# Token load split and moved, wave copies ahead of high parts, and five mirrored halves from two rounded products

**Trace summary.** One profiled execution on the slowest core, in us unless ns is written; L12 is line 12 of the kernel. 1 busy time (PEld: TensorE's weight loads), 2 busy tenths in 40 slices (PEclk: granted clock), 3 DMA queues, 4 the chain that ended last, 5 costly groups with the idle time before them and its releaser, 6 DMA issues.

```text
span 1440.8 us, 22196 instructions
## 1 busy us (share of the span) xinstructions
PE 1408.3 (98%) x8324; PEld 1148.5 (80%) x8324; DVE 506.7 (35%) x726; ACT 503.5 (35%) x712; POOL 782.9 (54%) x1034
## 2 busy tenths in 40 slices
PE   7999999999999999999999999999999999999997
PEld 5668888888888788888888867878788888888887
DVE  5576322222004832222200368975444222221003
ACT  5344333333214332322211467335434222232122
POOL 1484645545555755455555578563556554554553
PEclk9999999999999999999999999999999999999999
DMA  9964333332322323223322222200133233223221
GB/s 366 406 248 133 116 119 100 102 98 92 102 90 72 117 88 102 101 87 102 102 90 100 73 98 66 75 16 3 60 103 117 87 102 102 87 98 103 91 73 59
DMA packets 45238, 156.51 MB, mean 109 GB/s; under 512 B 5276, under 2 KB 8188, under 8 KB 45052
## 3 DMA queue, kind: packets, MB, share of 16 engines
q1 hardware_dynamic: 45180, 155.68, 31.8%
HBM read 153.56 MB, written 2.10 MB: 108 GB/s over the span
## 4 chain that ended last, share of the span: by engine, by line
PE 81%; DVE 8%; ACT 3%; DMA 3%; issue 3%; POOL 2%; SPq 1%; DVEq 0%; POOLq 0%; ACTq 0%
PE ps L1892 25%; PE ps L1894 25%; PE ps L1893 25%; POOL w_lo L607 2%; DVE tri_p L1301 1%; DMA raw<-weight_units 1%; DMA xT<-tokens_by_channel 1%; DVE tri_x L1301 1%; PE ps L2428 1%; DMA wm_early<-mod_units 1%; ACT w_hi L815 1%; DVE mid_sq L1304 1%; DVE act_lo L1304 1%; PE ps L2484 1%; DVE rAR L1304 0%
## 5 line engine op out<-in xcount | busy, mean ns | idle before, releaser
L607 POOL TENSOR_TENSOR w_lo<-raw,w_hi 128x256 fp32r<-128x256 f32 x932 | 691.7, 775 | 562.3 <-ACT w_hi L815 562.0
L1892 PE MATMUL ps<-act_hi,w_hi 128*128 128x512 f32 x1264 | 496.6, 393 | 2.8 <-DVE act_lo L1304 2.0
L1894 PE MATMUL ps<-act_hi,w_lo 128*128 128x512 f32 x1264 | 492.0, 389 | 0.0
L1893 PE MATMUL ps<-act_lo,w_hi 128*128 128x512 f32 x1264 | 491.9, 389 | 0.0
L815 ACT ACTIVATE w_hi<-raw 128x1024 fp32r<-128x1024 f32 x233 | 244.8, 1054 | 422.7 <-PE ps L1894 386.5
L1892 PEld LDWEIGHTS ps<-act_hi,w_hi 128*128 128x128 f32 x1264 | 237.3, 188 | 58.9 <-issue 5.2
L1894 PEld LDWEIGHTS ps<-act_hi,w_lo 128*128 128x128 f32 x1264 | 237.3, 188 | 49.8
L1893 PEld LDWEIGHTS ps<-act_lo,w_hi 128*128 128x128 f32 x1264 | 237.3, 188 | 49.7 <-issue 1.4
L1892 PE MATMUL ps<-hid_hi,w_hi 128*128 (+2 forms) x568 | 214.6, 378 | 0.0
L1893 PE MATMUL ps<-hid_lo,w_hi 128*128 (+2 forms) x568 | 214.1, 377 | 0.0
L1894 PE MATMUL ps<-hid_hi,w_lo 128*128 (+2 forms) x568 | 214.1, 377 | 0.0
(11 more groups left out here) (330 smaller groups left out, 1076.7 us busy)
## 6 DMA issues: line engine op xcount, KB each, us to landing
raw<-weight_units SPq DMA_DIRECT2D x233, 512.0 KB, 3.4
wm_mid<-mod_units SPq DMA_DIRECT2D x14, 512.0 KB, 14.7
wm_ring<-mod_units SPq DMA_DIRECT2D x9, 512.0 KB, 14.6
wm_early<-mod_units SPq DMA_DIRECT2D x8, 512.0 KB, 10.0
wm_late<-mod_units SPq DMA_DIRECT2D x8, 512.0 KB, 5.1
x_tok<-tokens SPq DMA_DIRECT2D x4, 512.0 KB, 5.7
wm_first<-mod_units SPq DMA_DIRECT2D x4, 512.0 KB, 11.3
wm_w<-mod_units SPq DMA_DIRECT2D x4, 512.0 KB, 16.5
```

Source lines behind the costliest of these rows:

```text
L607: ins = nc.gpsimd.tensor_tensor(w_lo[:, slot, c], raw[:, slot, c], w_hi[:, slot, c].bitcast(f32), SUB)
L1892: nc.tensor.matmul(o, wh, xh, start=start, stop=False, **check)
L1893: nc.tensor.matmul(o, wh, xl, start=False, stop=False, **check)
L1894: return nc.tensor.matmul(o, wl, xh, start=False, stop=stop, **check)
```

**Old kernel.**

| | before |
|---|---|
| time, median of 3 | 1442.32 us |
| profiled execution: time, span | 1442.63 us, 1440.8 us |
| PE busy | 1408.3 us (98%) |
| POOL busy | 782.9 us (54%) |
| DVE busy | 506.7 us (35%) |
| ACT busy | 503.5 us (35%) |
| HBM read | 153.56 MB |

**Reference program.**

```python
def fourier_mix(a, w_out):
    B, L, D = a.shape
    ag = a.reshape(B, L, FNET_GROUPS, FNET_GROUP_DIM).astype(jnp.float32)
    f = jnp.fft.fft2(ag, axes=(1, 3), norm="ortho").real
    return f.astype(a.dtype).reshape(B, L, D) @ w_out
...
    sh1, sc1, gt1, sh2, sc2, gt2 = ada_params(c, w_mod[i], b_mod[i])
    a_lat = modulate(h_lat, g_norm_mix[i], sh1, sc1)
    y_lat = fourier_mix(a_lat, w_fnet_out[j])
    h_lat = h_lat + gt1 * y_lat
    h_lat = h_lat + gt2 * conv_ffn(modulate(h_lat, g_norm_ffn[i], sh2, sc2),
                                   w_ffn_up[i], w_ffn_conv[i], b_ffn_conv[i], w_ffn_down[i])
```

**Patch.** The token load into `xT` is cut in two: tiles 0 and 1 (on the first buffer of `wm_early`) are loaded as soon as that buffer's last row has been read, tiles 2 to 7 behind the fourth further unit. The constants are loaded one unit earlier. In ScalarE's loop the copy of the next waves and the square come ahead of the high part. For the five units 3 to 7 the mirrored half is no longer one fp32 product of `raw`: ScalarE rounds the second half into `w_hi`, VectorE writes the rest into `w_lo`, and TensorE makes two rounded products into the same bank. `w_hi` and `w_lo` are written again after the fold. Channel product 2 and the rows behind it change places with the first mirrored product. One square sum on VectorE moves behind the loop.

```diff
--- before.py
+++ after.py
@@ -344,6 +344,10 @@
         def dc_column(y):
             return y.rearrange("p (m f) -> p m f", f=NY)[:, :, NY - 1]
 
+        def second_half(tile, u):
+
+            return tile[:, u % RING, :].rearrange("p (g h n) -> p h g n", g=GROUPS, h=2)[:, 1, :, :]
+
         def waves(y, m, f):
 
             return y.rearrange("p (m r h j) -> p m h r j", r=2, h=2, j=P)[:, m, f, :, :]
@@ -371,6 +375,7 @@
         mod_blocks = view("mod_blocks", [P, ROW_COLS], o_acc)
         mirror = view("mirror", [P, P], o_acc + 4 * ROW_COLS)
         edge_col = view("edge_col", [P, SB], o_acc + 4 * (ROW_COLS + P))
+        mirror_r = view("mirror_r", [P, P], o_acc + 4 * (ROW_COLS + P + SB), f32r)
         mod_acc3 = view("mod_acc3", [P, D], o_hid + 4 * (FT * T + 7 * D))
         junk = view("junk", [P, D], o_hid + 4 * FT * T + 4 * TT_ * (D + NY))
 
@@ -524,8 +529,8 @@
                 if i == KT - 1:
                     load_unit(0)
                 if i == 2 * KT - 3:
+                    sp.dma_start(const[:, :], a_const).then_inc(sem("loaded_once"), 16)
                     load_unit(U_FNET)
-            sp.dma_start(const[:, :], a_const).then_inc(sem("loaded_once"), 16)
             load_unit(U_FNET + 1)
             load_unit(U_FNET + 2)
             sp.wait_ge(sem("opened"), 3)
@@ -537,11 +542,14 @@
             load_unit(U_FNET + 3)
             load_some(2 * KT + 4, 3)
             sp.wait_ge(sem("seq_mm"), KT)
-            load_some(3 * KT - 1, 4)
+            load_some(3 * KT - 1, 1)
+            sp.wait_ge(sem("wm_rows"), rows_through(2 * KT - 1))
+            sp.dma_start(xT[:, 0:2, :], a_xt[:, 0:2, :]).then_inc(sem("loaded_x0"), 16)
+            load_some(3 * KT, 2)
             sp.wait_ge(sem("wm_rows"), rows_through(2 * KT + 2))
-            sp.dma_start(xT[:, :, :], a_xt).then_inc(sem("loaded_once"), 16)
             load_unit(U_FNET + 4)
-            load_some(3 * KT + 3, 3)
+            sp.dma_start(xT[:, 2:KT, :], a_xt[:, 2:KT, :]).then_inc(sem("loaded_once"), 16)
+            load_some(3 * KT + 2, 4)
             load_unit(U_FNET + 5)
             load_some(3 * KT + 6, 2)
             load_unit(U_FNET + 6)
@@ -907,12 +915,19 @@
             def x0_square(m):
                 squares(sem("x_new"), sem("x_sq"), m, sumsq[:, :] if m == 0 else sq_buf[:, m, :])
 
+            def half_high(u):
+                after(raw_full[u % RING], 16 * (u // RING + 1))
+                after(unit_used, u - RING + 1)
+                nc.scalar.activation(second_half(w_hi, u), second_half(raw, u), ACT.Copy).then_inc(sem("half_hi"), 1)
+
+            q_out(0)
             for m in range(KT):
-                q_out(m)
-                if m:
-                    x0_square(m - 1)
+                if m + AHEAD < KT:
+                    half_high(U_FNET + m + AHEAD)
+                if m + 1 < KT:
+                    q_out(m + 1)
+                x0_square(m)
                 high_n(U_FNET + m + AHEAD)
-            x0_square(KT - 1)
 
             def root(which):
 
@@ -1352,6 +1367,11 @@
                 chain(nc.vector.tensor_copy(mirror[:, 0:1], ident[:, 0:1]))
                 chain(nc.vector.tensor_copy(mirror[:, 1:P], ident[:, 1:P][:, ::-1]), "edge_set")
 
+            def half_low(u):
+
+                after(sem("half_hi"), u - U_FNET - AHEAD + 1)
+                tt(second_half(w_lo, u), second_half(raw, u), second_half(w_hi, u).bitcast(f32), SUB, "half_lo")
+
             def unit_fold(u):
 
                 after(sem("mirrored"), u - U_FNET + 1)
@@ -1444,8 +1464,9 @@
             stt(edge[:, 0:NP - 1], edge[:, 0:NP - 1].bitcast(f32), edge_mask[:, 2:3], edge_part[:, 0:NP - 1], MUL, ADD)
             tt(f_lo[:, :, 0], ps[:, EDGE_BANK, DC_FIRST:DC_FIRST + GROUPS], f_hi[:, :, 0].bitcast(f32), SUB, "y_lo")
             unit_fold(U_FNET + 2)
+            chain(nc.vector.tensor_copy(mirror_r[:, :], mirror[:, :]))
             mod_out(GT1)
-            after(sem("loaded_once"), 2 * 16)
+            after(sem("loaded_x0"), 2 * 16)
 
             def x0_sum(m):
                 after(sem("x0_sum"), m - 1)
@@ -1453,11 +1474,14 @@
                 nc.vector.tensor_tensor(sumsq[:, :], sumsq[:, :], sq_buf[:, m, :], ADD).then_inc(sem("x0_sum"), 1)
 
             for m in range(KT):
+                if m + AHEAD < KT:
+                    half_low(U_FNET + m + AHEAD)
+                if m == 2:
+                    after(sem("loaded_once"), 2 * 16)
                 x0_new(m)
                 if m + AHEAD < KT:
                     unit_fold(U_FNET + m + AHEAD)
-                if m == KT - 2:
-                    x0_sum(KT - 3)
+            x0_sum(KT - 3)
             x0_sum(KT - 2)
             mod_out(SH2)
             after(sem("y_sd"), 1)
@@ -1985,17 +2009,20 @@
                     after(sem("y_lo"), KT)
                 else:
                     after(sem("units_folded"), m)
-                second = raw[:, u % RING, :].rearrange("p (g h n) -> p h g n", g=GROUPS, h=2)[:, 1, :, :]
-                nc.tensor.matmul(ps[:, MIRROR_BANK, :], mirror[:, :], second, start=True, stop=True).then_inc(sem("mirrored"), 1)
+                if m < AHEAD:
+                    nc.tensor.matmul(ps[:, MIRROR_BANK, :], mirror[:, :], second_half(raw, u), start=True, stop=True).then_inc(sem("mirrored"), 1)
+                else:
+                    after(sem("half_lo"), m - AHEAD + 1)
+                    nc.tensor.matmul(ps[:, MIRROR_BANK, :], mirror_r[:, :], second_half(w_hi, u), start=True, stop=False)
+                    nc.tensor.matmul(ps[:, MIRROR_BANK, :], mirror_r[:, :], second_half(w_lo, u), start=False, stop=True).then_inc(sem("mirrored"), 1)
 
             channel(0)
             rows_of(SH1, (4, 5))
             channel(1)
             rows_of(SH1, (6, 7))
+            channel(2)
             mirror_rows(0)
-            rows_of(GT1, (0,))
-            channel(2)
-            rows_of(GT1, (1, 2))
+            rows_of(GT1, (0, 1, 2))
             channel(3)
             mirror_rows(1)
             rows_of(GT1, (3,))
```

**Estimate beforehand.** A closed VectorE-ScalarE chain was taken to bound the Fourier stage: 2.4 us gained by the first fold, 4.5 lost in four rounds, 0.4 perhaps gained by channel products, 0.2 lost at the tail; net about +1.9, likeliest 1444.2 us, range 1441.0 to 1447.0.

**Effect.** About level: a run takes 0.23% more time than it did.

The changed kernel took 1446.04 us, the median of 12 runs (1445.11 to 1448.17), against 1442.57 us for the kernel before in 12 runs beside it. The ratio is 1.0023, with a 95% interval of 1.0015 to 1.003. That is 3.5 us slower. The profiled execution after, 1446.63 us, is one of the slower of its twelve, 0.6 us above their median, and lies 4.0 us above the one before.

A forecast was written before the change was run, and what follows sets the result against it.

The forecast's parts named there:

- What bounds the stage: Fourier stage: a closed chain between VectorE and ScalarE sets the pace, not TensorE; a round takes 5.22 us, 5.25 with the release.
- The load: Split token load: first two tiles before 57 us, most of VectorE's 5.29 us wait gone, first fold ends 2.4 us sooner.
- the earlier channel products: Channel products moved ahead of the first mirrored product: may give 0.4 us.
- The longer round: Fourier rounds: 5.25 us becomes 6.7, or about 6.4; four rounds before the last fold, each 1.1 us longer, +4.5 us.
- The rest: VectorE, ahead of the token sum: the half's rest adds 1.15 us to each round's chain.
- The half copy: ScalarE, behind the high part: the half copy adds 0.62 us to each round's chain, as the square of 512 columns took.
- The wave copy: ScalarE: the new order takes the wave copy, 0.36 us, off each round's chain.
- The tail: Behind the last fold: a second square sum costs about 0.2 us; the dense stages keep their length.
- the strongest way to a clearly slower kernel: TensorE idles over 2 us every round; if its last waves and levels run at the 0.61 clock, the time is 1446.5 us.

**Why the kernel became 3.5 us slower, and what the prediction made of it.**

**The cause.** The mirrored halves from two rounded products made the kernel slower, because the half's copy on ScalarE and its rest on VectorE came to stand in the closed chain that paces the Fourier stage. In the kernel before, a round ran: token sum and fold on VectorE, high part on ScalarE, wave copy on ScalarE, next token sum, 5.28 us. After the change it ran: token sum, fold, high part, half copy, rest, next token sum, 6.42 us. TensorE, to whom the products gave back some 0.3 us a unit (from the start of the mirrored work to the start of the second wave product behind it are 0.66 us after, 63.62 to 64.28, and 0.98 us before, 70.98 to 71.96), waited for the rest of every one of the five units, 6.2 us in all. With only the half products taken out of the change the kernel took 1438.07 us, 8.0 less than with them. Between the two profiled executions the FFN's first product moved by 8.3 us: 0.96 us of that lies at the first fold, 5.86 in the four rounds and 1.51 behind the last fold. With the half products alone added to the kernel before it took 1448.05 us, 5.5 more. This outweighed the gain of the moved loads, 3.2 us by themselves.

**The forecast.** It said 1444.2 us, 1.9 us slower, with a change within 0.2% as the likeliest outcome (0.59) and a loss beyond that at 0.32. Measured were 3.5 us, 0.23%, so the direction was right, and the outcome that had been given 0.32 came.

**What bounds the stage: right.** The prediction said that a chain between VectorE and ScalarE sets the pace and not TensorE or the loads. The moved loads alone took the first token sum 3.5 us and the last fold 3.0 us forward, kept the round at 5.28 us and brought the kernel to 1439.38 us, although DMA moved about 410 GB/s up to 80 us. The limit of TensorE lies close below: without the half products the round fell to 5.06 us, and there the fold waited 1.2 us for TensorE.

**The load: right.** A gain of 2.4 us by the end of the first fold, and 0.4 from the earlier channel products, was forecast; 3.1 us were measured (64.12 to 61.02 us). 0.4 us of that came since the last operation of the first token sum took 0.75 and not 1.15 us, GpSimd having all but ended. How much the channel products gave was not isolated: the stretch ahead of the token sums ended between 53.06 and 54.37 us in the five profiled executions with moved loads, and 53.06 and 54.19 came from code that was the same up to there.

**The longer round: right in size, in part by luck.** 6.4 to 6.7 us was forecast for the round and 6.42 measured, 4.56 us for the four rounds against a forecast of 4.5. The parts differ. The rest took 0.73 and not 1.15 us in four of five rounds, and 1.13 in the first. The forecast came down from 6.7 to about 6.4 by letting the last operation of the token sum run free of GpSimd, 0.75 instead of 1.15 us; that gives 6.3, and the opposite happened: it took 1.31 us beside GpSimd. Two errors of opposite sign nearly cancelled. The half copy took 0.61 us, as estimated from the square of the same width.

**The wave copy: right.** It was said to leave the chain, and it did, but with the half products present this was worth nothing by itself: the round is 6.42 us with the old order of the copies as well. So the sum took its 0.36 us off rightly, but it was the half's rest that hid the copy and not the new order. Without the half products the rounds shorten from 5.28 to 5.06 us.

**The tail: mis-sized.** The prediction gave 0.2 us, the price of a second square sum, for everything behind the last fold. From its end to the FFN's first product there were 18.34 us before and 20.57 after, 2.2 us more. In the profiled execution 1.5 of that is TensorE's clock: after an idle of 1.78 us ahead of the last waves the granted clock was 0.57 in 92 to 96 us, so mostly at 1.2 and not at 2.4 GHz, and waves and levels took 4.71 instead of 3.19 us. This was named as the strongest way to a clearly slower kernel, priced at 1446.5 us, which is 2.3 us above the forecast, and left out of the sum. Its condition was put too high: TensorE was to idle over 2 us in every round, and it idled 0.6, 1.0 and three times 1.5 us. The other 0.7 us: both square sums on VectorE now stand behind the last token sum and take 2.2 instead of 1.1 us, the last token sum took 0.3 us longer, and a wait of 0.7 us for GpSimd's sum ahead of it is gone. The other executions bear this split out. Where the square sum stays in the loop the tail is 18.36 us (the moved loads alone) and 18.37 us (the half products alone); where it is moved and the clock stays at 1.00 it is 19.06 us (no half products), 19.20 (TensorE kept busy) and 19.04 (the rest behind the token sum).

The sum is then -3.1 us for the first fold, +4.56 for the rounds and +2.2 for the tail, together 3.7 us, which is the delay of the FFN's first product, beside 3.5 us in the times. The forecast was 1.9.

**What stays open.** That the clock is on the path was shown in one execution: with TensorE kept busy ahead of the last waves they took 3.19 us and the tail was 1.4 us shorter, but the median fell by only 0.7 us, to 1445.37, which is not clear of noise. With the half products alone the last waves waited 1.76 us at the same place and the clock stayed at 1.00. So an idle of this length does not bring the fall every time, and how often it does in the changed kernel was not measured. The start of the Fourier stage, too, moves by up to about 1 us from one execution to the next, so a reading of a few tenths between two of them is weak.

**Contention.** VectorE's operations on SBUF alone collide with GpSimd's, and either side can pay. The last token operation took 0.75 us in the round where GpSimd ended within 0.1 us of its start, and 1.31 us where GpSimd worked on; the folds, with one operand in PSUM, took 0.70 us each in every round. The rest took only 0.73 us although GpSimd had begun a low part before it, while with GpSimd idle (half products alone, first round) it took 0.69. There GpSimd paid instead; these are its low parts from 60 to 68 us of the changed kernel (shortest, median and longest in ns, first and last start):

```profile
L615 POOL TENSOR_TENSOR w_lo<-raw,w_hi x4: 730/738/1183, 62.2 to 64.7; 128x256 fp32r<-128x256 f32 x4
```

The longest, 1.18 us, began at 62.88 us, while the rest ran from 62.74 to 63.47. The Trainium skill, page "SBUF — State Buffer", section "SBUF: two separate sides", says that a VectorE operation with two SBUF inputs and a GpSimd operation that reads SBUF share one pair of ports under an exclusive lock, which the first to start keeps. By that rule the rest that starts inside a GpSimd operation should have waited for its end at 62.92 us, 0.2 us; the trace shows the wait of the second GpSimd operation, but none in the rest's 0.73 us, so it agrees in part.

**What to carry to other kernels.**

When a stage is paced by a closed chain across engines, cost each new operation by where it stands in each engine's program order, not by its engine's load: 0.61 us on ScalarE and 0.73 us on VectorE, two engines busy 35% of the time, cost over a microsecond a round, while the saving on the busiest engine was worth nothing here, since that engine was waiting. A change made of several parts should be timed in parts: the loads alone gave 3.2 us, the whole without the half products 4.5, and the half products turned that into a loss of 3.5. Moving an operation out of one link can bring another in: with the rest behind the token sum, the half copy left the chain and the mirrored products entered it.

**What the runs showed of the hardware that was not expected.**

TensorE's granted clock is not given by the length of the idle ahead of a burst. After 1.78 us of idle it was 0.57 over the next slice in the changed kernel; after 1.76 us at the same place in the kernel with the half products alone it was 1.00. Several idles of 1.54 us between 68 and 83 us in the changed kernel left it at 1.00. The falls seen elsewhere came with longer idles: 0.61 over 64 to 68 us in the kernel before, whose idle of 1.96 us ended at 62.82 us; 0.69 over 60 to 64 us around an idle of 2.43 us with the rest behind the token sum; 0.58 and 0.57 over 60 to 68 us around an idle of 4.02 us with the half products alone. Nor did the clock fall at the idle itself: in the changed kernel the burst began at 91.16 us at full pace, a product every 0.12 us, and only from about 92.4 us on did a product take 0.21 to 0.22 us. What tells the two idles of 1.8 us apart stays open.
